# Third block's attention: two convolution channels, the convolution's norm and the attention's divide in another order

**Profile.** How to read it: one execution, slowest core, us unless ns; L and a number is a source line. 1 busy time by engine, 2 the same in 40 slices (tenths; PEclk the granted TensorE clock), 3 DMA queues, 4 the chain that set the end, 5 groups by cost and what they waited for, 6 DMA issues and landing times.

```text
span 2476.9 us, 37237 instructions
## 1 busy us (share of the span) xinstructions
PE 2158.9 (87%) x13494; PEld 1797.7 (73%) x13494; DVE 1543.3 (62%) x2782; ACT 949.2 (38%) x1700; POOL 765.7 (31%) x740
## 2 busy tenths in 40 slices
PE   7999997999899898799996999897976778777878
PEld 6998977999899896699995999886952333232323
DVE  4555648654865677676467564545676767676664
ACT  4444354444344435334445453444431212211111
POOL 0000018000820280280000000001167777777774
PEclk9999999999899999899997999986988888999999
DMA  5555525555465462355532456531499999999997
GB/s 181 174 170 180 196 93 172 196 174 174 153 208 172 147 205 85 111 179 189 173 130 86 147 183 197 169 118 56 138 361 409 409 409 409 409 410 409 409 409 310
DMA packets 154327, 551.77 MB, mean 223 GB/s; under 512 B 17488, under 2 KB 19920, under 8 KB 153184
## 3 DMA queue, kind: packets, MB, share of 16 engines
q0 software_dynamic: 80640, 293.64, 30.4%
q1 hardware_dynamic: 70512, 244.87, 30.2%
q10 hardware_dynamic: 3056, 11.72, 1.3%
HBM read 549.11 MB, written 1.05 MB: 222 GB/s over the span
## 4 chain that ended last, share of the span: by engine, by line
PE 69%; DMA 12%; DVE 10%; POOL 4%; issue 3%; ACT 2%; DVEq 0%; ACTq 0%; POOLq 0%
PE psum L442 18%; PE psum L444 18%; PE psum L443 18%; PE psum L1990 8%; DMA freed<-in_peer_v,idxs 4%; DMA space<-in_peer_u,idxs 4%; PE psum L507 3%; DMA dab<-in_peer_u,idxs 2%; DVE xl L1502 2%; POOL freed L2629 1%; DMA vt<-in_peer_v,idxs 1%; DVE sq L2307 1%; DVE h L1515 1%; POOL space L2614 1%; DVE wl L399 1%
## 5 line engine op out<-in xcount | busy, mean ns | idle before, releaser
L399 DVE TENSOR_TENSOR wl<-raw,wh 128x1024 fp32r<-128x1024 f32 (+1 forms) x475 | 606.6, 1282 | 542.5 <-ACT wh L393 540.2
L442 PE MATMUL psum<-xh,wh 128*128 128x272 f32 (+1 forms) x2760 | 819.3, 297 | 114.1 <-DVE xl L1502 80.3
L444 PE MATMUL psum<-xh,wl 128*128 128x272 f32 (+1 forms) x2760 | 809.6, 293 | 0.0
L443 PE MATMUL psum<-xl,wh 128*128 128x272 f32 (+1 forms) x2760 | 807.8, 293 | 0.0
L393 ACT ACTIVATE wh<-raw 128x1024 fp32r<-128x1024 f32 (+1 forms) x475 | 487.1, 1035 | 421.6 <-PE psum L444 411.3
L442 PEld LDWEIGHTS psum<-xh,wh 128*128 128x128 f32 x2760 | 538.5, 195 | 126.6 <-issue 89.2
L443 PEld LDWEIGHTS psum<-xl,wh 128*128 128x128 f32 x2760 | 539.4, 195 | 0.2
L444 PEld LDWEIGHTS psum<-xh,wl 128*128 128x128 f32 x2760 | 539.1, 195 | 0.0
L1990 PE MATMUL psum<-freed,space 128*128 128x512 f32 x564 | 274.4, 634 | 84.7 <-ACT space L1825 57.5
L1990 PEld LDWEIGHTS psum<-freed,space 128*128 128x128 f32 x564 | 109.2, 202 | 247.2 <-issue 181.0
L443 PE MATMUL psum<-hidl,wh 128*128 128x272 f32 (+1 forms) x960 | 275.7, 287 | 0.0
(11 more groups left out here) (331 smaller groups left out, 2445.2 us busy)
## 6 DMA issues: line engine op xcount, KB each, us to landing
raw<-in_gu SPq DMA_DIRECT2D x176, 512.0 KB, 4.3
raw<-in_dn SPq DMA_DIRECT2D x96, 512.0 KB, 4.2
space<-in_ada POOLq DMA_DIRECT2D x48, 512.0 KB, 4.8
raw<-in_up SPq DMA_DIRECT2D x32, 512.0 KB, 3.9
raw<-in_in SPq DMA_DIRECT2D x30, 512.0 KB, 3.7
raw<-in_dn SPq DMA_DIRECT2D x32, 384.0 KB, 3.1
raw<-in_na_qkv SPq DMA_DIRECT2D x24, 512.0 KB, 3.8
raw<-in_da_qkv SPq DMA_DIRECT2D x24, 512.0 KB, 4.4
```

Of the source, the lines that this page charges most:

```text
L399: v.tensor_tensor(wl[:, n % SLOTS, 0:width], raw[:, n % SLOTS, 0:width], wh[:, n % SLOTS, 0:width].bitcast(F32), ALU.subtract).then_inc(sp ...
L442: pe.matmul(dst, wh[:, s, w_], xh_, start=first, stop=False)
L443: pe.matmul(dst, wh[:, s, w_], xl_, start=False, stop=False)
L444: mm = pe.matmul(dst, wl[:, s, w_], xh_, start=False, stop=last)
```

**Old kernel.**

| what | value |
|---|---|
| time, median of 3 | 2468.63 us |
| profiled execution, own time | 2478.62 us |
| its span in the profile | 2476.9 us |
| TensorE busy | 2158.9 us (87%) |
| VectorE busy | 1543.3 us (62%) |
| ScalarE busy | 949.2 us (38%) |
| GpSimd busy | 765.7 us (31%) |
| mean granted TensorE clock | 0.936 |

**Reference program.**

```python
def third_block(x, c, w_ada, b_ada, norm1_g, w_in, conv_w, q_norm_g, k_norm_g, sinks, rel_bias,
                conv_out_g, attn_out_g, w_out, norm2_g, peer_wq, peer_keys, peer_u, peer_v):
    ...
        h = rms_norm_3(x, norm1_g[l]) * (1.0 + sc1[:, None]) + sh1[:, None]
        proj = h @ w_in[l]
        b_gate, c_gate, hc, q, k, v = jnp.split(proj, splits, axis=-1)
        y_conv = short_conv(b_gate, c_gate, hc, conv_w[l])      # b_gate * conv3(c_gate * hc)
        q = rms_norm_3(q.reshape(bsz, s, N_HEADS, HEAD_DIM), q_norm_g[l])
        k = rms_norm_3(k.reshape(bsz, s, N_KV_HEADS, HEAD_DIM), k_norm_g[l])
        v = v.reshape(bsz, s, N_KV_HEADS, HEAD_DIM)
        y_attn = window_attention(q, k, v, rel_bias, sinks[l])
        mixed = jnp.concatenate([group_rms_norm(y_conv, conv_out_g[l], CONV_GROUPS),
                                 group_rms_norm(y_attn, attn_out_g[l], N_HEADS)], axis=-1)
        x = x + g1[:, None] * (mixed @ w_out[l])
        ...
        x = x + g2[:, None] * peer_ffn(h2, peer_wq[l], peer_keys[l], peer_u[l], peer_v[l])

def window_attention(q, k, v, rel_bias, sinks):     # 8 heads of 64, blocks of 128 queries, window 128
    ...
    scores = jnp.where(valid[None, :, None, None], scores + bias, -jnp.inf)
    ...
    m = jnp.maximum(scores.max(axis=-1), sink)
    p = jnp.exp(scores - m[..., None])
    denom = p.sum(axis=-1) + jnp.exp(sink - m)
    o = jnp.einsum('bnkgqj,bnjkd->bnkgqd', p, vw.astype(jnp.float32)) / denom[..., None]
    ...
```

**Modification.** Convolution channels 2 and 3 leave the place behind `in3`'s last block and are computed on VectorE behind the second and the third step's logits. On TensorE the group sums come behind the last turns and the fifth values, and the spread behind the sixth values. On VectorE the four scalings of the convolution come behind the attention's divide, and so do the four residuals (`dve_rest`); on ScalarE the attention's root comes ahead of the four convolution copies.

```diff
--- before.py
+++ after.py
@@ -1170,13 +1170,11 @@
             turned(n)
             if n:
                 values(n - 1)
-            if n == N - 2:
-                pe.wait_ge(wa_logits, N)
-                group_sums(pe, bank[0], 4, 6)
-            if n == N - 1:
-                pe.wait_ge(conv_inverse, 1)
-                group_spread(pe, 0, 4, lambda t: bank[1 + t // 2][:, t % 2 * SEQ:(t % 2 + 1) * SEQ])
+        pe.wait_ge(wa_logits, N)
+        group_sums(pe, bank[0], 4, 6)
         values(N - 1)
+        pe.wait_ge(conv_inverse, 1)
+        group_spread(pe, 0, 4, lambda t: bank[1 + t // 2][:, t % 2 * SEQ:(t % 2 + 1) * SEQ])
         pe.wait_ge(wa_copied, N)
         for i in range(2):
             pe.wait_ge(wa_scaled, i + 1)
@@ -1244,15 +1242,32 @@
         act.activation(cinv, bank[0][0:16, 0:SEQ], ACT.Sqrt, bias=eps[0:16, :], scale=1.0 / 64).then_inc(grms, 1)
         squares(0)
         squares(1)
+        act.wait_ge(wa_sums, 1)
+        act.activation(wa_stat(4), wa_stat(4), ACT.Sqrt).then_inc(wa_root, 1)
         for c in range(4):
             act.wait_ge(g_done, 6 + c + 1)
             act.activation(xh[:, c, 0:SEQ], br[:, 4 + c, 0:SEQ], ACT.Copy).then_inc(xh_ready, 1)
-        act.wait_ge(wa_sums, 1)
-        act.activation(wa_stat(4), wa_stat(4), ACT.Sqrt).then_inc(wa_root, 1)
         act.wait_ge(wa_back, 1)
         for c in range(4):
             act.activation(xh[:, 4 + c, 0:SEQ], wa_back_bank(c), ACT.Copy,
                            scale=col("attn_out_g_3", c)).then_inc(xh_ready, 1)
+
+    def dve_conv3(v, c):
+
+        v.wait_ge(conv_product, c + 1)
+        for k in range(3):
+            src = att[:, c, META - 2 + k:T1 - 2 + k]
+            w_ = col("conv_w_3", 4 * k + c)
+            dst = br[:, 4 + c, 0:SEQ]
+            if k == 0:
+                did(v.tensor_scalar(dst, src, w_, None, ALU.mult))
+            else:
+                settle(v)
+                ins = v.scalar_tensor_tensor(out=dst, in0=src, scalar=w_, in1=dst, op0=ALU.mult, op1=ALU.add)
+                if k == 1:
+                    did(ins)
+                else:
+                    ins.then_inc(conv_done, 1)
 
     def dve_wa(v):
 
@@ -1272,6 +1287,8 @@
             logits(n)
             if n == 1:
                 sink_terms(0)
+            if n in (1, 2):
+                dve_conv3(v, n + 1)
         sink_terms(1)
         v.wait_ge(grms, 2)
         v.reciprocal(cinv, cinv).then_inc(conv_inverse, 1)
@@ -1283,17 +1300,9 @@
         for i in range(2):
             v.wait_ge(wa_squared, i + 1)
             did(v.tensor_reduce(wa_stat(3, 8 * i, 8), wa_sq[i].rearrange("p (h d) -> p h d", d=64), AX, ALU.add))
-            if i == 0:
-                for c in range(4):
-                    v.wait_ge(g_spread, 3 + c // 2 + 1)
-                    v.scalar_tensor_tensor(out=br[:, 4 + c, 0:SEQ], in0=br[:, 4 + c, 0:SEQ],
-                                           scalar=col("conv_out_g_3", c),
-                                           in1=bank[1 + c // 2][:, c % 2 * SEQ:(c % 2 + 1) * SEQ], op0=ALU.mult,
-                                           op1=ALU.mult).then_inc(g_done, 1)
         settle(v)
         v.scalar_tensor_tensor(out=den, in0=wa_stat(3), scalar=1.0 / 64, in1=den, op0=ALU.mult,
                                op1=ALU.add).then_inc(wa_sums, 1)
-        dve_rest(v, lambda c: br[:, 4 + c, 0:SEQ], SEQ, 4)
         v.wait_ge(wa_root, 1)
         did(v.reciprocal(den, den))
         settle(v)
@@ -1301,6 +1310,12 @@
             v.tensor_tensor(wa_out[:, i, :].rearrange("p (h d) -> p h d", d=64),
                             bank[6 + i][:].rearrange("p (h d) -> p h d", d=64),
                             wa_stat(4, 8 * i, 8).unsqueeze(2).to_broadcast([P, WH, 64]), ALU.mult).then_inc(wa_scaled, 1)
+        for c in range(4):
+            v.wait_ge(g_spread, 3 + c // 2 + 1)
+            v.scalar_tensor_tensor(out=br[:, 4 + c, 0:SEQ], in0=br[:, 4 + c, 0:SEQ], scalar=col("conv_out_g_3", c),
+                                   in1=bank[1 + c // 2][:, c % 2 * SEQ:(c % 2 + 1) * SEQ], op0=ALU.mult,
+                                   op1=ALU.mult).then_inc(g_done, 1)
+        dve_rest(v, lambda c: br[:, 4 + c, 0:SEQ], SEQ, 4)
         for c in range(4):
             seq["xh"] += 1
             v.wait_ge(xh_ready, seq["xh"])
@@ -2266,22 +2281,9 @@
                                            scalar=small[:, 8:9] if t < 4 else col("k_norm_g_3"),
                                            in1=bank[5 + t // 2][:, t % 2 * SEQ:(t % 2 + 1) * SEQ], op0=ALU.mult,
                                            op1=ALU.mult).then_inc(g_done, 1)
-            elif b >= 7:
-                for c in (2 * b - 14, 2 * b - 13):
-                    v.wait_ge(conv_product, c + 1)
-                    for k in range(3):
-                        src = att[:, c, META - 2 + k:T1 - 2 + k]
-                        w_ = col("conv_w_3", 4 * k + c)
-                        dst = br[:, 4 + c, 0:SEQ]
-                        if k == 0:
-                            did(v.tensor_scalar(dst, src, w_, None, ALU.mult))
-                        else:
-                            settle(v)
-                            ins = v.scalar_tensor_tensor(out=dst, in0=src, scalar=w_, in1=dst, op0=ALU.mult, op1=ALU.add)
-                            if k == 1:
-                                did(ins)
-                            else:
-                                ins.then_inc(conv_done, 1)
+            elif b == 7:
+                dve_conv3(v, 0)
+                dve_conv3(v, 1)
         walk(v, x, dve_split, None, after_in3)
         v.wait_ge(late_in, 16 * 8)
         settle(v)
```

**Estimate beforehand.** It took hand-overs among VectorE, TensorE and ScalarE in the third block's window attention, not weight transfers, as the bound; 2.9 + 6.0 - 0.2 = 8.7 us, plus about 1 by clock, gave 2459 us, range 2449 to 2465.

**Effect.** New time over old: 0.9945, so faster.

| | before | after |
|---|---|---|
| median of 20 executions each | 2476.92 us | 2460.56 us |
| range | 2466.28 to 2483.49 us | 2455.98 to 2473.15 us |
| ratio | | 0.9945 (0.9931 to 0.9959) |
| profiled execution, own time | 2478.62 us | 2468.61 us |
| its span | 2476.9 us | 2466.9 us |

The account below looks back on a forecast made before the run.

Parts of the forecast that it names:

- Two convolution channels ahead of the first logits: Third block's window attention: channels 2 and 3 moved into VectorE's gaps behind later logits, so everything behind starts 2.9 us earlier.
- Sums, spread and divide in the new order: End of the attention: convolution norm's sums to turns back 14.5 us, not 20.5; scalings ahead of out3's residual cost about 0.2.
- What ends last in the new order: Attention's end: last turns 1.1, fifth values 1.6, sums 3.5, root 0.5, reciprocal 1.75, spread 3.8, turns back 1.9 us.
- Clock, about 1 us in the spread and the projection's first matmuls: Spread and out3's first matmuls may find a higher clock as TensorE's last idle stretches shorten, about 1 us more.
- The fast side: Turns and values: shorter idle ahead leaves full clock, about 4 us less, some 4 more behind them; about 2451 us.
- The slow side: Channels among the logits delay fourth logits and convolution squares beyond their gaps, scalings hold up out3; about 2472 us.

**Why the prediction held, and where it missed.**

The forecast was 2459 us in place of 2468.63, the median of three executions, from a sum of 8.7 us by order and about 1 us by clock. Measured were 2460.56 us against 2476.92, medians of 20 executions each, a ratio of 0.9945 (0.9931 to 0.9959), 13.6 us less (10.2 to 17.1). That 2459 and 2460.56 lie so close is in part luck. The base was 8.3 us too low, since two of its three executions came from the faster of two groups into which the kernel's executions fall, and the gain was about 4 us too small; taken from 2476.92, the forecast's gain gives 2467.3 us. The forecast gave 0.60 to a change within 0.5%; the ratio says 0.55%, with 0.5% inside its interval.

The main cause is the one that was named: work that nothing needed yet left a chain in which three engines hand over to each other. The stretch from the attention's first scores to the output projection's first matmul went from 43.4 to 31.8 us, 11.6 less.

- **Two convolution channels ahead of the first logits, 2.9 us.** Right. The logits started 2.5 us behind the first scores, not 5.45. Made alone, this part shortened the stretch by 3.0 us, and the channels among the logits held up nothing on the chain: the convolution's squares and the exponentials ran without a wait.
- **Sums, spread and divide in the new order, 6.0 us less 0.2.** The direction was right and the size a little low: this part alone shortened the stretch by 6.8 us, 0.5 of it by the clock, which rose within the sums (3.06 us, not 3.52). From the convolution norm's sums to the projection the old order took 20.1 us. It had last turns, copy, table load, last values, squares, reductions, residuals and divide one behind the other. With this part alone it took 10.9 us from the sums on, with 2.45 us of turns and values moved ahead of them.
- **What ends last in the new order.** Missed in kind. The sum took spread (3.8) and turns back (1.9) as the chain's end, with 0.2 for the scalings. The chain after has neither: behind the reciprocal it is VectorE's reductions, divide, scalings (1.56) and first residual (0.35), 5.35 us from 1714.69 to 1720.04. The turns back ran beside the scalings. With the new order alone and the channels left in place it was the same chain, although the spread ran mostly at half clock (3.4 us), so the clock did not decide the path. The two ways differ by only 0.5 us, so the sum survived the wrong path.
- **Clock, about 1 us in the spread and the projection's first matmuls.** Mis-sized, and put on the wrong instructions. In the trace of the change the clock rose from half to full at 1709.7 us, ahead of the sums: sums 1.84 us, not 3.5, and fifth values 0.94, not 1.6. That makes 2.3 us against the sum's terms. The spread ran at full clock too (2.03 us, not 3.77), but off the chain. The projection's start found half clock for longer, 3.1 us against 1.8, since it had fallen at 1716.5, at the end of the spread; from its first matmul to the last stage's first gather it took 55.6 us, 1.0 more than before.
- **The fast side, clock held through the steps, 2451 us.** As a mechanism it exists, and its size in the trace is near the forecast's 8 us: with six extra matmuls in TensorE's idle ahead of the third scores the clock stayed at 1.00, the six steps took 11.7 us rather than 18.3 with ScalarE busy 11.4 of them, and the stretch was 25.4 us, 6.4 less, beyond the 2.3 just named. The time does not follow: 2461.34 us, ratio 0.9942 against 0.9945 for the change itself. And a shorter idle alone does not ensure it. With the same 2.66 us of idle the changed kernel ran at half clock for 17.1 us in one trace and for 3.4 us in another (26.0 us for the stretch, so against this trace the extra matmuls gain only 0.6). The Trainium skill, TensorE: Matmul & The Clock Gate, section "What's actually happening", says that the point of the transition varies by 500 ns either way from run to run, and that the array is throttled unless activity releases it. The two traces agree that it varies, but by far more than that, and in the first of them TensorE was busy 16.3 of the 17.1 us before the clock rose. One trace of such a stretch is one draw.
- **The slow side, 2472 us.** It did not come. The two channels did hold up logits, the third by about 1.5 us and the fourth by about 0.6, but ScalarE took them up without a wait, and the convolution's squares waited for nothing.

The bookkeeping of the two first traces: 11.6 us less in the stretch, less 0.6 by which the attention started later and 1.0 given back behind it, is the 10.0 us between the spans. The executions say the same once they are sorted: those of each kernel fall in a faster and a slower group, and group against group the change takes 10.4 and 10.0 us. What stays open is the rest of the 13.6 us, which is that 12 of 20 executions lie in the faster group after the change and 7 of 20 before (with all later ones 16 of 28 and 21 of 64). The interval reaches down to 10.2, and eight further executions of the changed kernel gave 0.9963 (0.9938 to 0.9987), about 9 us, so there may be nothing to explain.

What parts the groups is not shown. The clock in TensorE's idle ahead of the third scores is a candidate: with that idle filled by extra matmuls, none of 10 executions of the kernel before lay above 2473.8 us, where 41 of 64 lie without, and none of 6 of the changed kernel above 2463.8, where 12 of 28 lie without. The fastest, 2466.0 and 2459.4 us, came no lower for it than the 2466.1 and 2455.4 without. Against it as the whole cause stands that 7.4 of the 13.2 us between the two traces of the changed kernel arose ahead of the stretch. Filling the idle in the kernel before shortened the stretch by 8.3 us in its trace and the time by 0.23% (0.08 to 0.39).

**What to carry to other kernels.**

When several engines hand over to each other and none is saturated, list what the next hand-over really needs and move the rest behind it; here that gave 11.6 us of 43.4 without taking out one instruction, 2.3 of them because the sums and the values ahead of them met a higher clock. Write down the chain of the new order by engine, since the place of the moved work shifts the end to an engine that was beside it before. Price work on TensorE at both granted clocks, and measure such a stretch from event to event inside a trace, as executions of one kernel differed by more than the gain. Take more than one such trace where the clock moves, and look at the list of times for groups before taking a median: here three executions gave a base 8.3 us below the median of twenty.

**What the runs showed of the hardware.**

One program can meet two clocks in the same stretch of short steps. With 2.66 us of idle on TensorE ahead of the third scores, the changed kernel ran at half clock for 17.1 us in one trace, with TensorE busy 16.3 of them, and for 3.4 us in the other, where the clock fell 5.5 us behind the first scores and rose while TensorE worked. With that idle filled by six extra matmuls, of no use to the result, the clock stayed at 1.00 through the steps and the stretch took 25.4 us, against 31.8 and 26.0 in the two traces without them. With eleven in the kernel before it took 35.1 us against 43.4, one trace each. So short steps held a full clock in both traces where the idle was filled, and in five of the six others, where it had fallen, it stayed at half for 17.1 to 23.9 us.

The table load for the root took 1.28 us in every trace; in the old order it stood in the chain, in the new one it ran beside the sums and cost nothing. The Trainium skill, ScalarE: Activation LUTs, section "What ACT_TABLE_LOAD costs", has about 1283 ns for the load, with which the trace agrees, and about 1380 ns more for a drain, which the trace does not show: in the kernel before, the load began 0.02 us behind the exponential ahead of it, and the root 0.02 us behind the load.
